# A gated recurrence that carries six key and value blocks of the attention behind it, with the memory normalised once for both layers

### What does this kernel compute?

```python
def rms_norm(x, gain):
    xf = x.astype(F32)
    y = xf * lax.rsqrt(jnp.mean(xf * xf, axis=-1, keepdims=True) + NORM_EPS)
    return (y * gain.astype(F32)).astype(x.dtype)

def memory_cross_attention(h, mem_n, wq, wkv, wo):
    ...
    q = (h @ wq).reshape(bsz, s, XA_HEADS, XA_HEAD_DIM)
    k, v = jnp.split(mem_n @ wkv, 2, axis=-1)
    ...
    scores = jnp.einsum('bthd,bmhd->bhtm', q, k).astype(F32) * (XA_HEAD_DIM ** -0.5)
    p = jax.nn.softmax(scores, axis=-1).astype(v.dtype)
    o = jnp.einsum('bhtm,bmhd->bthd', p, v).reshape(bsz, s, d)
    return o @ wo

def reference(...):
    ...
    for layer in range(DEPTH):
        h = rms_norm(x, norm_mix[layer])
        ...
            mix = hgrn2_mixer(h, c_w_in[o], lower_bounds[layer], c_onorm[o], c_w_out[o])
        x = x + mix.astype(x.dtype)
        xa = memory_cross_attention(rms_norm(x, norm_xattn[layer]), rms_norm(mem, norm_mem[layer]),
                                    xa_wq[layer], xa_wkv[layer], xa_wo[layer])
        x = x + xa.astype(x.dtype)
        ...
```

### What does the change do?

Six of layer 1's eight key and value blocks are computed inside the recurrence. The memory, whose mean square is the same for both layers, gets both layers' gains in layer 0; the copy for layer 1 goes to device memory and comes back into the `gates` tile when layer 1's input projection is done. From unit 2 on, each unit of the recurrence ends with two products of 128x256 on TensorE, eight units a block and one unit without, 54 units in all; in each ninth unit ScalarE copies the two finished halves out of bank 6 into a free part of the ring's tile. The head's sum of squares moves from bank 6 to bank 4, which adds a wait of the next head's state products on the previous head's norm. After the recurrence one DMA moves the six results to their places in `proj` and another brings layer 1's normed memory for the two blocks that are left. The sums of x's norm are made in pieces behind the four output blocks instead of between the key and value blocks.

```diff
-B_COUT, B_XA1 = 51, 55
+B_KV1, B_COUT, B_XA1 = 51, 57, 55
 NBLK = 71
+AHEAD = 6
...
+        mem_ahead = gates[:, :, :].rearrange("p b (x n) -> p (b x) n", n=M)
+
+        def mem_ahead_pe(pe, u):
+
+            b, part = divmod(u - 2, 9)
+            if not 0 <= b < AHEAD or part == 8:
+                return
+            n = B_KV1 + b
+            if part == 0:
+                if b == 0:
+                    pe.wait_ge(S("mem_in"), 48)
+                pe.wait_ge(S(f"weights{n % RING}"), (n // RING + 1) * 16)
+                for h in range(2):
+                    pe.wait_ge(S(f"tile_free{h}"), 2 + n)
+            w = ring[:, n % RING, :].rearrange("p (k n) -> p k n", k=DT)
+            h = part // 4
+            for k in (2 * (part % 4), 2 * (part % 4) + 1):
+                half = slice(h * P, h * P + P)
+                lhs, rhs = (w[:, k, half], mem_ahead[:, k, :]) if b < 4 else (mem_ahead[:, k, half], w[:, k, :])
+                mm = nc.tensor.matmul(bank[6][:, h * M:h * M + M], lhs, rhs, start=(k == 0), stop=(k == DT - 1))
+            if part % 4 == 3:
+                mm.then_inc(S(f"tile_ready{h}"), 1)
+
+        def mem_ahead_act(act, u):
+
+            b, part = divmod(u - 2, 9)
+            if not 0 <= b < AHEAD or part != 8:
+                return
+            act.wait_ge(S("tile_ready1"), B_KV1 + b + 1)
+            for h in range(2):
+                nc.scalar.activation(X[10 + b][:, h * M:h * M + M], bank[6][:, h * M:h * M + M],
+                                     ACT.Copy).then_inc(S(f"tile_free{h}"), 1)
...
                 for h in ended(u, 12):
                     act.wait_ge(S("head_summed"), h + 1 + 20)
-                    step(nc.scalar.activation(lnt, bank[6][:, :], ACT.Ln, bias=eps6, scale=1.0 / P))
+                    step(nc.scalar.activation(lnt, bank[4][:, :], ACT.Ln, bias=eps6, scale=1.0 / P))
                     if h > 0:
                         act.wait_ge(S("c_done"), h)
                     nc.scalar.activation(rst, lnt, ACT.Exp, scale=-0.5).then_inc(S("head_rstd"), 1)
+                mem_ahead_act(act, u)
...
                     pe.wait_ge(S("c_tok"), h + 1)
                     if h > 0:
                         pe.wait_ge(S("c_state"), h)
+                        pe.wait_ge(S("head_rstd"), h + 20)
                     for c in range(CH - 1):
                         mm = nc.tensor.matmul(bank[4][:, c * P:c * P + P], chunks(KDT[h % 2])[:, c, :], chunks(VTc[h % 2])[:, c, :],
                                               start=True, stop=True)
@@ -1428,12 +1464,14 @@
                     pe.wait_ge(S("head_squared"), h + 1 + 20)
                     if h > 0:
                         pe.wait_ge(S("head_rstd"), h + 20)
-                    nc.tensor.matmul(bank[6][:, :], ones, sqt, start=True, stop=True).then_inc(S("head_summed"), 1)
-
-
-
-
-        memn = proj[:, 24:32, :]
+                    nc.tensor.matmul(bank[4][:, :], ones, sqt, start=True, stop=True).then_inc(S("head_summed"), 1)
+                mem_ahead_pe(pe, u)
...
+        mem_raw = proj[:, 24:32, :]
+        memn = [proj[:, 16:24, :], proj[:, 24:32, :]]
...
-            def load_mem(done, n):
-                sp.wait_ge(S(done), n)
-                sp.dma_start(memn[:, :, 0:M], mem_d.rearrange("(k p) t -> p k t", p=P)).then_inc(S("mem_in"), 16)
-
+            mem1_rows = mem1_d.rearrange("p (k n) -> p k n", n=M)
             load_blocks(RING, 15)
-            load_mem("b_done", BT)
-            load_blocks(RING + 15, 12)
+            sp.wait_ge(S("b_done"), BT)
+            sp.dma_start(mem_raw[:, :, 0:M], mem_d.rearrange("(k p) t -> p k t", p=P)).then_inc(S("mem_in"), 16)
+            load_blocks(RING + 15, 4)
+            sp.wait_ge(S("mem1_done"), 1)
+            sp.dma_start(mem1_rows, mem_raw[:, :, 0:M]).then_inc(S("mem_in"), 16)
+            load_blocks(RING + 19, 8)
             load_blocks(RING + B_XA0 + 8, 6)
             moe_sync(sp, 0)
             load_blocks(B_CIN, 2)
             load_blocks(B_CIN + 2, 16)
-            load_mem("c_done", CHEADS)
-            load_blocks(B_COUT + 2, 12)
+            sp.wait_ge(S("mem_in"), 32)
+            sp.wait_ge(S("tile_ready1"), B_KV1)
+            sp.dma_start(mem_ahead, mem1_rows).then_inc(S("mem_in"), 16)
+            load_blocks(B_KV1 + 2, 6)
+            sp.wait_ge(S("c_done"), CHEADS)
+            sp.wait_ge(S("tile_free1"), 2 + B_COUT)
+            sp.dma_start(proj[:, 0:2 * AHEAD, 0:M], extra[:, 10:10 + AHEAD, :].rearrange("p a (x n) -> p (a x) n", n=M)).then_inc(
+                S("mem_in"), 16)
+            sp.dma_start(memn[1][:, :, 0:M], mem1_rows).then_inc(S("mem_in"), 16)
+            load_blocks(B_COUT + 2, 6)
             load_blocks(B_XA1 + 10, 6)
...
-                    rstd_act(act, step, 4, T)
-                    split_stream_act(act, 3, 4)
+                    rstd_act(act, step, N_MIX1, T)
+                    split_stream_act(act, 3, N_MIX1)
                     hgrn_act(act, step)
-                act.wait_ge(S("b_done") if L == 0 else S("c_done"), BT if L == 0 else CHEADS)
-                act.wait_ge(S("mem_in"), 16 * (L + 1))
-                norm_act(act, step, 4 * L + 1, memn, M)
-                for h in range(2):
-                    act.wait_ge(S(f"tile_free{h}"), 2 + fx)
-                drain_copies("act", act, fx, 4, 0, proj, 0, M)
-                square_act(act, 4 * L + 2, xT, T)
-                drain_copies("act", act, fx + 4, 2, 0, proj, 8, 256)
-                rstd_act(act, step, 4 * L + 2, T)
-                split_stream_act(act, 3 * L + 1, 4 * L + 2)
+                    square_act(act, N_XAT[1], xT, T, lambda t: act.wait_ge(S(f"tile_free{t % 2}"), 2 + B_COUT + t // 2 + 1))
+                else:
+                    act.wait_ge(S("b_done"), BT)
+                    act.wait_ge(S("mem_in"), 16)
+                    norm_act(act, step, N_MEM, mem_raw, M)
+                    for h in range(2):
+                        act.wait_ge(S(f"tile_free{h}"), 2 + fx)
+                    drain_copies("act", act, fx, 4, 0, proj, 0, M)
+                    square_act(act, N_XAT[0], xT, T)
+                    drain_copies("act", act, fx + 4, 2, 0, proj, 8, 256)
+                rstd_act(act, step, N_XAT[L], T)
+                if L == 1:
+                    act.wait_ge(S("mem_in"), 80)
+                split_stream_act(act, 3 * L + 1, N_XAT[L])
                 drain_copies("act", act, fx + 6, 2, 0, proj, 12, 256)
                 drain_copies("act", act, fx + 8, 4, 0, proj, 16, T)
                 act.wait_ge(S("tile_free1"), 2 + fx + 12)
...
                     project_split_pe(pe, B_CIN, 16, 3)
-                    pe.wait_ge(S("tile_free0"), 2 + B_COUT)
-                    pe.wait_ge(S("tile_free1"), 2 + B_COUT)
+                    pe.wait_ge(S("tile_free0"), 2 + B_KV1)
+                    pe.wait_ge(S("tile_free1"), 2 + B_KV1)
                     hgrn_pe(pe)
                     pe.wait_ge(S("c_done"), CHEADS)
 
-                project_pe(pe, fx - 4, 2, hT, T)
-                norm_pe(pe, 4 * L + 1, M)
-                project_pe(pe, fx - 2, 2, hT, T)
-                pe.wait_ge(S("norm_done"), DT * (4 * L + 2))
-                project_pe(pe, fx, 4, memn, M)
-                project_pe(pe, fx + 4, 2, memn, M, tokens_out=True)
-                norm_pe(pe, 4 * L + 2, T)
-                project_pe(pe, fx + 6, 2, memn, M, tokens_out=True)
+                if L == 1:
+                    for b in range(4):
+                        project_pe(pe, B_COUT + b, 1, hT, T)
+                        if b > 0:
+                            norm_pe(pe, N_XAT[1], T, [2 * b - 2, 2 * b - 1])
+                    norm_pe(pe, N_XAT[1], T, [DT - 2, DT - 1])
+                    pe.wait_ge(S("mem_in"), 80)
+                else:
+                    project_pe(pe, B_AOUT, 2, hT, T)
+                    norm_pe(pe, N_MEM, M)
+                    project_pe(pe, B_AOUT + 2, 2, hT, T)
+                    pe.wait_ge(S("norm_done"), DT * (N_MEM + 1))
+                    project_pe(pe, fx, 4, memn[0], M)
+                    project_pe(pe, fx + 4, 2, memn[0], M, tokens_out=True)
+                    norm_pe(pe, N_XAT[0], T)
+                project_pe(pe, fx + 6, 2, memn[L], M, tokens_out=True)
                 project_split_pe(pe, fx + 8, 4, 3 * L + 1)
                 xattn_pe(pe, L)
...
-                    norm_dve(dve, 4, xT, hT, T, gains("mix", 1))
+                    norm_dve(dve, N_MIX1, xT, hT, T, gains("mix", 1))
                     hgrn_dve(dve, step)
-                drain_residual(dve, fx - 4, 2, 0)
-                norm_dve(dve, 4 * L + 1, memn, memn, M, gains("mem", L))
-                drain_residual(dve, fx - 2, 2, 4)
-                drain_copies("dve", dve, fx, 4, 1, proj, 0, M)
-                drain_copies("dve", dve, fx + 4, 2, 1, proj, 8, 256)
-                norm_dve(dve, 4 * L + 2, xT, hT, T, gains("xat", L))
+                if L == 1:
+                    drain_residual(dve, B_COUT)
+                else:
```

(70 more changed lines are left out.)

### What does the profiler show before the change?

The page is one execution under the profiler, slowest core; times in us unless marked ns, Lnnn a source line. Parts: engine busy times, 40 slices in busy tenths (PEclk is TensorE's granted clock), DMA queues, the critical chain, the costliest instruction groups (busy, mean ns, idle before and its releaser), DMA issues.

```text
span 2063.5 us, 21147 instructions
## 1 busy us (share of the span) xinstructions
PE 1752.2 (85%) x7884; PEld 1242.5 (60%) x7884; DVE 824.2 (40%) x1285; ACT 509.3 (25%) x897; POOL 518.8 (25%) x332
## 2 busy tenths in 40 slices
PE   6998988699979998858997699967789998949995
PEld 3875776488844776624443488856646775624443
DVE  3166674544441033131222414689921323222223
ACT  2034434544320112110001304444410203100002
POOL 3342341143300052210000344466600332110001
PEclk9998988799989999978998799999989999979997
DMA  4221700000001431029996222200012320079993
GB/s 169 102 82 61 261 5 1 0 1 1 1 20 62 143 104 60 0 101 349 362 371 255 108 91 92 102 1 1 1 43 101 142 102 1 0 277 362 372 352 142
DMA packets 40983, 247.71 MB, mean 120 GB/s; under 512 B 3920, under 2 KB 5968, under 8 KB 23504
## 3 DMA queue, kind: packets, MB, share of 16 engines
q1 hardware_dynamic: 28608, 200.62, 26.5%
q0 software_dynamic: 7696, 29.36, 3.9%
q10 hardware_dynamic: 4608, 16.78, 2.0%
HBM read 206.90 MB, written 39.85 MB: 120 GB/s over the span
## 4 chain that ended last, share of the span: by engine, by line
PE 73%; DVE 14%; ACT 4%; issue 3%; DMA 3%; POOL 2%; DVEq 0%; ACTq 0%; SPq 0%; POOLq 0%
PE banks L1785 11%; PE banks L218 8%; PE banks L274 7%; PE banks L276 7%; PE banks L275 7%; PE banks L1795 5%; PE banks L215 3%; PE banks L342 3%; DVE work L465 3%; PE banks L1394 2%; PE banks L361 2%; PE banks L177 2%; PE banks L1802 2%; PE banks L1522 1%; PE banks L350 1%
## 5 line engine op out<-in xcount | busy, mean ns | idle before, releaser
L274 PE MATMUL banks<-x_hi,w_hi 128*128 128x512 f32 x752 | 303.2, 403 | 22.3 <-DVE w_lo L232 10.2
L275 PE MATMUL banks<-x_lo,w_hi 128*128 128x512 f32 x752 | 297.0, 395 | 0.0
L276 PE MATMUL banks<-x_hi,w_lo 128*128 128x512 f32 x752 | 296.4, 394 | 0.0
L244 POOL TENSOR_TENSOR w_lo<-ring,w_hi 128x2048 fp32r<-128x2048 f32 x42 | 197.3, 4699 | 290.4 <-DVE w_hi L238 290.4
L1785 PE MATMUL banks<-ring,proj 128*128 128x512 f32 x512 | 227.3, 597 | 0.0
L274 PEld LDWEIGHTS banks<-x_hi,w_hi 128*128 128x128 f32 x752 | 144.2, 192 | 61.9 <-issue 20.1
L260 POOL TENSOR_TENSOR x_lo<-hT,x_hi 128x512 fp32r<-128x512 f32 x48 | 72.0, 1531 | 406.6 <-ACT x_hi L252 336.1
L311 DVE COPY proj<-banks 128x512 f32 (+3 forms) x55 | 33.7, 613 | 347.6 <-PE banks L276 267.3
L275 PEld LDWEIGHTS banks<-x_lo,w_hi 128*128 128x128 f32 x752 | 144.1, 192 | 31.6 <-issue 2.3
L276 PEld LDWEIGHTS banks<-x_hi,w_lo 128*128 128x128 f32 x752 | 143.9, 191 | 30.9
L1785 PEld LDWEIGHTS banks<-ring,proj 128*128 128x128 f32 x512 | 95.3, 191 | 109.7 <-issue 107.7
(11 more groups left out here) (401 smaller groups left out, 2877.2 us busy)
## 6 DMA issues: line engine op xcount, KB each, us to landing
ring<-in_wst SPq DMA_DIRECT2D x71, 1024.0 KB, 4.8
ring<-in_moe SPq DMA_DIRECT2D x32, 2048.0 KB, 9.8
ring<-in_moe SPq DMA_DIRECT2D x32, 1024.0 KB, 11.7
proj<-sorted_rows SPq DMA_DIRECT2D x32, 512.0 KB, 4.4
sorted_rows<-proj ACTq DMA_DIRECT2D x32, 512.0 KB, 9.4
sorted_rows<-con POOLq DMA_DIRECT2D x1, 12288.0 KB, 53.6
xT<-in_x SPq DMA_DIRECT2D x1, 2048.0 KB, 9.9
proj<-in_mem SPq DMA_DIRECT2D x2, 1024.0 KB, 5.9
```

Source lines behind the costliest of these rows:

```text
L244: nc.gpsimd.tensor_tensor(w_lo[b % RING][:, :], ring[:, b % RING, :], w_hi[b % RING][:, :], ALU.subtract).then_inc(S("w_split"), 1)
L274: nc.tensor.matmul(bk[:, :], wh[:, t, sl], x_hi[:, t, :], start=(t == 0), stop=False)
L275: nc.tensor.matmul(bk[:, :], wh[:, t, sl], x_lo[:, t, :], start=False, stop=False)
L276: mm = nc.tensor.matmul(bk[:, :], wl[:, t, sl], x_hi[:, t, :], start=False, stop=(t == DT - 1))
```

### How fast was the old version?

| | |
|---|---|
| median of 3 runs | 2069.3 us (2059.58 to 2071.03) |
| profiled execution, own time | 2066.0 us |
| its span | 2063.5 us |
| TensorE (PE) busy | 1752.2 us, 85% |
| VectorE (DVE) busy | 824.2 us, 40% |
| ScalarE (ACT) busy | 509.3 us, 25% |
| GpSimd (POOL) busy | 518.8 us, 25% |
| chain that ended last | PE 73%, DVE 14%, ACT 4%, issue 3%, DMA 3% |

### Faster or slower?

The kernel now needs 2.2% less time.

The kernel went from 2065.29 us (median of 4 runs, 2059.58 to 2071.03) to 2019.9 us (median of 4, 2016.92 to 2025.19): a ratio of 0.9776, 95% interval 0.9754 to 0.9798, or 45 us. The profiled execution took 2016.92 us, with a span of 2014.7 us against 2063.5 before.

The account below looks back on a forecast made before the run. The prediction took gapless TensorE to bound the time behind the recurrence, and VectorE to be the limit inside it. Its sum was 2069.3 - 45.0 + 1.5 + 7 = 2033 us, range 2020 to 2052.

Parts of the forecast that it names:

- the 45.0 us forecast: Behind the recurrence: six key and value blocks (27.8 and 13.8 us) and the memory's second norm (3.45 us) leave TensorE's path.
- TensorE would wait 1.5 us for the last residual add and square: After the fourth output block, with x's norm sums no longer between key and value blocks: an added cost of 1.5 us.
- the extra gains in layer 0 and the memory's trip to device memory: Ahead of the recurrence: these hide behind longer work, so no cost was charged.
- the 5.1 us gap for the split of the first query weights: After the last two key and value blocks: the split still follows them, so the 5.1 us gap stays.
- VectorE sets a head at about 18.85 us: In the recurrence: VectorE is the limit, busy 18.5 of a head's 19 us.
- the charge of 1 us a head, 7 us in all: In the recurrence: TensorE nearly fills the head and three score banks absorb only part of its lateness, adding 7 us.
- estimated 18 us: In the recurrence: TensorE's issue per head with the products, without overlapping tails and lower-clock stretches; busy times sum to 21 us.
- eight pairs of products a head, 7 us: In the recurrence: 41.6 us of products over 48 units, 0.87 us each, about 7 us a head.
- fuller work shortens the stretches at the lower clock: In the recurrence: fuller work should shorten TensorE's lower-clock stretches, seen as 0.82 and 0.91 of full speed in two heads.
- The case that the prediction feared most: In the recurrence: clock stays low, each inserted pair's 1.73 us lands on the chain, 83 us, giving 2109 us; no chance stated.
- the start of the sum, 2069.3 us: Whole kernel: the time before the change, 2069.3 us, from which the forecast's savings and costs were counted.

### Why the time fell further than the range allowed

The prediction was 2033 us with a range of 2020 to 2052, and the kernel took 2019.9 us. It is 0.1 us below the range. The direction and the mechanism were right; the size was not, 36 us against 45.

What made the time fall: 41.6 us of key and value products left the stretch behind the recurrence, where TensorE is the only engine that counts, and ran inside the recurrence, which cost 0.2 us there. With only these products put back behind the recurrence, and all the rest of the change kept, the kernel took 2066.88 us against 2069.05 of the kernel before (ratio 0.999, interval 0.9972 to 1.0008). That placement is nearly all of the gain. A smaller part is the second norm of the memory, 3.45 us, which is read from the traces: with the products put back it was hidden, because six hand-overs of 0.8 us between the blocks, which the kernel before does not have, outweigh it.

Step by step:

- That products leaving the stretch behind the recurrence leave the time was right. Of the 45.0 us forecast (products and the memory's norm) 43.9 came: from the first output product to the first query product the time fell from 127.4 to 83.4 us. The missing 1.0 us is the first pair of output blocks, 30.2 us instead of 29.2: TensorE's granted clock was 0.50 for about their first 5 us, before for the first 3. This is scatter, as in two runs with VectorE's gather of the score tiles cut to a quarter of its columns the same products took 30.25 us in the kernel before and 29.20 in the changed one.
- That TensorE would wait 1.5 us for the last residual add and square was wrong; it waited for nothing. Its program has the sums of two earlier tiles to make first (half of 3.43 us for eight matmuls), and the add and square of the last tiles finish under them.
- That the extra gains in layer 0 and the memory's trip to device memory hide behind longer work was right: from layer 0's output products to the recurrence's first score tile, the stretch in which they lie, the kernel before took 743.0 us and the changed one 743.2.
- That the 5.1 us gap for the split of the first query weights stays was right: 5.10 us before and after.
- That VectorE sets a head at about 18.85 us was right: 18.84 us before, 18.85 after, 18.82 with the products taken out of the recurrence, and 16.7 us in the kernel before once VectorE's gather is cut to a quarter of its columns, whether the clock in the head is 0.90 or 1.00.
- The step that failed is the charge of 1 us a head, 7 us in all, for a TensorE that nearly fills the head. With the products in their place the recurrence took 161.15 us to VectorE's last instruction, with them behind it 160.93: 0.2 us. The reason for the charge was that TensorE's busy time of 13.7 to 14.8 us a head and 7 us of products make 21 us, more than the head. The prediction itself said that busy time holds overlapping tails and stretches at the lower clock, estimated 18 us, and charged for it all the same. What TensorE needs was measured where it is the limit: 17.16 us a head with the gather cut in the changed kernel, 23.2 us with the products doubled, both with TensorE busy in the whole head. Against 18.85 us that leaves 1.7 us of room in a head. That the three score banks cover what lateness there is within the head fits the 0.2 us, but no run changed their number. The estimate also took eight pairs of products a head, 7 us, where a head carries seven, 6.1 us.
- That fuller work shortens the stretches at the lower clock was right: the granted clock was 0.91 and 0.82 in two heads before and 1.00 in the same heads after. Nothing was earned by it, as VectorE is the limit at either clock: a head without the products takes 18.82 us at 0.91. The case that the prediction feared most, the lower clock in the whole recurrence at a price of 83 us, did not come.

The recurrence did grow by 1.4 us, from 159.80 to 161.20 us, and 1.2 of them are there with the products put behind it too. They sit in the close of the last head, where units are no longer long enough to hide a wait. The sum of squares now shares bank 4 with the state products, so these wait until ScalarE has made the norm of the head before. The chain of waits at this place, before and then after:

```profile
1504.68 0.61 ACT ring L1331
1505.33 0.95 PE banks L1411 x6
```

```profile
1502.05 0.61 ACT ring L1364
...
1503.17 0.69 ACT work L1373
...
1503.88 0.64 ACT work L1376
...
1504.66 1.63 PE banks L1447 x6
```

L1373 and L1376 are the logarithm and the exponential of that norm. VectorE waits 4.47 us for the state products where it waited 2.45:

```profile
1506.30 0.29 DVE L1243 COPY ring<-banks 128x128 f32<-128x128 f32 x1 [2.45 <-PE banks L1411]
```

```profile
1506.32 0.29 DVE L1277 COPY ring<-banks 128x128 f32<-128x128 f32 x1 [4.47 <-PE banks L1447]
```

It gets 0.9 us back at the last norm, whose sum of squares took 2.07 us at a granted clock of 0.50 before and 1.13 us at 1.00 now. No run undid the move of the bank alone, so this is read from the traces.

The Trainium skill says of TensorE's busy time, in "Trainium Kernel Development and Optimization", Performance Expectations, that "matmul busy time (the `TensorMatrix` row) is a bad metric for how close a kernel is to roofline, because matmuls are pipelined", and names the share of the weight loads as a better one. This case agrees: a head before had 13.9 us of matmul busy time and 12.1 us of weight loads, and the need was 11.1 us. Weight loads and 6.1 us of products make 18.2 us, which fits the head; busy time and products make 20.0, which doesn't.

The 13 us between 2033 and 2019.9 add up: 5.6 us for the recurrence (7 charged, 1.4 taken) and 1.5 us for the wait that never came, less 1.0 us for the output blocks, are the prediction's own 6 us. Another 4 us is the start of the sum, 2069.3 us, the median of three runs of the kernel before, where four runs gave 2065.29 and thirteen later ones 2069.05. About 3 us are left, within the scatter of code that didn't change. So leaving the range by 0.1 us was in part chance: the traces show the change itself at 43.9 - 1.4 = 42.5 us, and 2069.3 - 42.5 = 2026.8 us would have been inside. The charge of 7 us was wrong all the same.

### What carries over to other kernels?

Ask which engine fills the period of a pipelined stage, and count what the others really issue there: rows of matmuls back to back at full clock, not busy time, which grows with latency and with a low clock. In this kernel the sum with the moved work, issued in pieces of 0.87 us, stayed under the period by 1.7 us in 18.85; that was enough for the moved work to be free, and its whole time at the old place was the gain. When work has to share a bank or buffer to make room, look for the new wait where the pipeline drains, not where it is full.

### What did the runs show of the hardware?

- TensorE held a share of 97% busy (18.25 of 18.85 us) beside a VectorE at 98% (18.39 us) with no loss to either, while a DMA brought about one 1 MB block a head (57 GB/s in that head against 1).
- VectorE's instructions are not of fixed length beside GpSimd's. With gathers 3.5 us a head shorter, the head fell by 2.2 us only, and an elementwise product of 128x512 went from 0.69 to 0.98 us. The Trainium skill, "SBUF — State Buffer", SBUF: two separate sides, says that the two engines share one pair of ports as an exclusive lock, which a VectorE instruction with two inputs from this memory contends for with a GpSimd instruction that reads it. The traces agree: the instructions whose length moves are those with two such inputs, while the gather, whose tile comes from the banks, stays at 0.29 us for 128 columns. In two neighbouring heads of the kernel before, the same product (L1209, one of VectorE's 128x256 products of queries and decays) takes 0.94 us beside GpSimd's and 0.42 us in a stretch of 4.16 us in which GpSimd is idle:

```profile
1418.57 0.94 DVE L1209 TENSOR_TENSOR work<-proj,work 128x256 f32<-128x256 f32 x1
1428.89 0.42 DVE L1209 TENSOR_TENSOR work<-proj,work 128x256 f32<-128x256 f32 x1
1431.13 1.27 POOL L1377 TENSOR_TENSOR work<-work,hT 128x512 f32<-128x512 f32 x1 [4.16 <-ACT proj L1325]
```

So part of the 18.4 us for which VectorE counts as busy in a head is delay beside GpSimd. No run took GpSimd's work out of the recurrence to show how much.

- In the kernel before, the granted clock fell to the lower level, 0.50, in the recurrence at about 1411 us, after idle gaps of 1.2, 1.9 and 0.9 us between score tiles, and at about 1428 us in the next head, after gaps of 1.2 and 1.9 us; with the gaps filled it stayed at 1.00 from the second to the seventh head. It was 0.50 at the start of the first output products in both kernels, and they took 29.2 us before and 30.2 us after, where 27.7 us is the time at full clock, measured when the moved products ran directly ahead of them.
